# Every second weight block multiplied on the full array in the stages between mixer and FFN

### What does this kernel compute?

```python
y_lru = (gelu(lru_gate) * h) @ w_lru_out
y_sc = (sc_b * causal_dwconv(sc_c * sc_h, sc_conv_w)) @ w_sc_out
merged = sigmoid(g_lru + b_merge[0]) * y_lru + sigmoid(g_sc + b_merge[1]) * y_sc
x = layer_norm(ALPHA * x + merged @ w_mix_out, ln1_g, ln1_b)

q, k, v = heads(x @ w_q), heads(mem @ w_k), heads(mem @ w_v)   # 4 heads of 256
att = softmax(q k^T / 16) @ v                                  # 256 memory tokens
x = layer_norm(ALPHA * x + att @ w_xo, ln2_g, ln2_b)
...
```

### What was edited?

In the 56 tiles between mixer and FFN, the blocks with odd k are multiplied by one matmul of 128 columns; the blocks with even k stay two matmuls of 64 columns. The tiles of the mixer's input and of the FFN keep 64 columns.

```diff
--- before.py
+++ after.py
@@ -509,11 +509,15 @@
                 if n == 1 or n % CH == 0 or n - 1 in LRU_TILES:
                     pe.wait_ge(*loaded("w", n))
 
-            def columns(o, w, rhs, first, last):
-
-                for c in range(0, P, COLS):
-                    ins = mm(o[c:c + COLS], w[:, c:c + COLS], rhs, start=first, stop=last)
+            def columns(o, w, rhs, first, last, cols=COLS):
+
+                for c in range(0, P, cols):
+                    ins = mm(o[c:c + cols], w[:, c:c + cols], rhs, start=first, stop=last)
                 return ins
+
+            def block_columns(n, k):
+
+                return P if N_SCO <= n < N_FFN and k % 2 else COLS
 
             def tile(n, o, rhs, k_wait=None):
 
@@ -521,7 +525,7 @@
                 for k in range(KC):
                     if k_wait:
                         k_wait(k)
-                    last = columns(o, block_of(n, k), rhs[:, k, :], k == 0, k == KC - 1)
+                    last = columns(o, block_of(n, k), rhs[:, k, :], k == 0, k == KC - 1, block_columns(n, k))
                 last.then_inc(tile_done, 1)
 
             def three(o, w, t, first, last):
@@ -628,7 +632,7 @@
                         if c == 0 and k == KC - 1:
                             pe.wait_ge(dg_last, i + 1)
                         last = columns(ps[:, B_FOLD[i], c * N68:(c + 1) * N68], block_of(n, k), dev_gain[:, k, :], k == 0,
-                                       k == KC - 1)
+                                       k == KC - 1, block_columns(n, k))
                     last.then_inc(tile_done, 1)
 
             def normed(i, k):
@@ -650,7 +654,7 @@
                     for e in range(4):
                         for k in range(2):
                             last = columns(ps[:, B_QT[2 * hd + half], e * WIN:(e + 1) * WIN], block_of(n, 2 * e + k),
-                                           q[:, 2 * hd + k, :], k == 0, k == 1)
+                                           q[:, 2 * hd + k, :], k == 0, k == 1, block_columns(n, k))
                     last.then_inc(tile_done, 1)
 
 
```

### What did one profiled run look like?

The page is one execution under the profiler, slowest core; times in us unless marked ns, Lnnn a source line. Parts: engine busy times, 40 slices in busy tenths (PEclk is TensorE's granted clock), DMA queues, the critical chain, the costliest instruction groups (busy, mean ns, idle before and its releaser), DMA issues.

```text
span 345.2 us, 10560 instructions; the slowest of 8 cores (337.8 to 345.2 us)
## 1 busy us (share of the span) xinstructions
PE 281.5 (82%) x4836; PEld 234.3 (68%) x4836; DVE 145.3 (42%) x298; ACT 130.0 (38%) x239; POOL 13.1 (4%) x43
## 2 busy tenths in 40 slices
PE   6774989999797999458786869797687999979862
PEld 6563878888686988458675869797566567647330
DVE  2634458877575785822057123310444021121215
ACT  2614656866565576600117111212145131121300
POOL 0060000000000000000020000000120000000000
PEclk9896999999898999998899889899999999999968
DMA  7999999999999989999999999829999999999901
GB/s 166 346 267 346 337 330 344 335 324 340 340 332 336 291 284 252 304 341 343 327 347 333 346 325 349 285 62 322 293 322 328 341 345 336 349 339 338 349 9 30
DMA packets 15500, 103.82 MB, mean 301 GB/s; under 512 B 1760, under 2 KB 1888, under 8 KB 3552
## 3 DMA queue, kind: packets, MB, share of 16 engines
q1 hardware_dynamic: 14704, 100.00, 87.8%
q10 hardware_dynamic: 752, 3.15, 2.8%
HBM read 102.88 MB, written 0.26 MB: 299 GB/s over the span
## 4 chain that ended last, share of the span: by engine, by line
PE 68%; DMA 15%; issue 11%; SPq 2%; DVE 2%; ACT 1%; DVEq 0%
PE ps L515 35%; DMA ring<-in_stream 15%; PE ps L529 7%; PE ps L530 7%; PE ps L531 7%; PE ps L726 5%; PE ps L708 4%; PE ps L719 1%; SPq L480 1%; PE ps L606 1%; SPq L475 1%; SPq L470 1%; PE ps L756 0%; DVE stats L1251 0%; DVE act L1259 0%
## 5 line engine op out<-in xcount | busy, mean ns | idle before, releaser
L515 PE MATMUL ps<-act,ring 128*64 128x68 f32 x1728 | 60.7, 233 | 20.4 <-issue 20.0
L515 PEld LDWEIGHTS ps<-act,ring 128*64 128x64 f32 x1728 | 58.2, 146 | 23.3 <-issue 22.4
L515 PE MATMUL ps<-xw,ring 128*64 128x68 f32 x1536 | 49.0, 225 | 9.1 <-DMA ring<-in_stream 4.6
L515 PEld LDWEIGHTS ps<-xw,ring 128*64 128x64 f32 x1536 | 47.2, 139 | 12.5 <-DMA ring<-in_stream 7.6
L529 PE MATMUL ps<-x_hi,lw_hi 128*128 128x512 f32 x64 | 26.3, 410 | 3.7 <-DVE lw_lo L1010 3.7
L531 PE MATMUL ps<-x_hi,lw_lo 128*128 128x512 f32 x64 | 25.9, 405 | 0.0
L530 PE MATMUL ps<-x_lo,lw_hi 128*128 128x512 f32 x64 | 25.9, 404 | 0.0
L726 PE MATMUL ps<-ring,hf 128*64 128x256 f32 (+1 forms) x120 | 22.0, 504 | 4.2 <-DMA ring<-in_stream 4.2
L1042 DVE SCALAR_TENSOR_TENSOR u<-ps,par,u 128x511 f32<-128x511 f32 (+2 forms) x24 | 18.0, 749 | 13.9 <-ACT u L865 13.3
L515 PE MATMUL ps<-act,more 128*64 128x68 f32 x448 | 17.1, 237 | 7.6 <-issue 7.6
L708 PE MATMUL ps<-ring,act 128*64 128x512 f32 x88 | 20.6, 593 | 1.9 <-issue 1.9
(11 more groups left out here) (194 smaller groups left out, 434.1 us busy)
## 6 DMA issues: line engine op xcount, KB each, us to landing
ring<-in_stream SPq DMA_DIRECT2D x79, 1024.0 KB, 20.9
more<-in_stream SPq DMA_DIRECT2D x12, 1024.0 KB, 16.9
ring<-in_xt SPq DMA_DIRECT2D x3, 512.0 KB, 8.8
ring<-in_stream SPq DMA_DIRECT2D x2, 512.0 KB, 9.3
ring<-in_gates SPq DMA_DIRECT2D x2, 512.0 KB, 21.7
mem_t<-in_memt ACTq DMA_DIRECT2D x1, 1024.0 KB, 12.0
mem_n<-in_memn ACTq DMA_DIRECT2D x1, 1024.0 KB, 17.8
mask<-in_masks ACTq DMA_DIRECT2D x1, 512.5 KB, 11.3
```

The lines of the kernel that those rows point to most:

```text
L515: ins = mm(o[c:c + COLS], w[:, c:c + COLS], rhs, start=first, stop=last)
```

### How fast was the old version?

| | before |
|---|---|
| median of 3 runs | 344.25 us (343.88 to 345.38) |
| profiled execution, own time | 347.3 us |
| span of its slowest core | 345.2 us |
| spans of the 8 cores | 337.8 to 345.2 us |
| TensorE matmul (PE) busy | 281.5 us, 82% |
| TensorE weight load (PEld) busy | 234.3 us, 68% |
| VectorE (DVE) / ScalarE (ACT) busy | 145.3 / 130.0 us |
| DMA | 103.82 MB, mean 301 GB/s |

### What did the forecast say?

It took the weight stream and TensorE's way through the 40 tiles before the attention as bounds. 9 us there and about 5 us behind the attention, with little FFN slack to give back, made +13 us: 357 us, between 345 and 369.

### Faster or slower?

Change in run time: +41.1%.

The changed kernel takes 487.03 us (median of 4 runs, 486.6 to 488.13) against 344.81 us: a ratio of 1.4112, with a 95% interval of 1.4047 to 1.4178. The forecast was 357 us, with 369 as its upper bound. The direction was right; the size was a tenth of what came.

The account below looks back on a forecast made before the run.

Parts of the forecast that it names:

- The path: Whole kernel: the end moves with when TensorE gets through the 40 tiles before the attention; the FFN gives little back.
- The pauses: In the 40 tiles before the attention: pauses after some 128 records, 3.17 us of issue, should shrink or vanish.
- The pair of blocks: Tiles before the attention: a pair goes from 0.41 to 0.49 us, over 160 pairs +13 us at most, 9 taken.
- The clock: In the 40 tiles before the attention: no clock term; 0.49 us was used for all 160 pairs.
- The rival: Tiles before the attention: switch hidden, pair 0.385 us, TensorE there 4 us earlier, time 340.5 us; chance of faster 0.11.

### Why was the prediction wrong in size?

The main cause: alternating block by block between two 64-column tiles and the full array makes TensorE switch eight times per weight tile. At full clock the switches and the longer full-array blocks raise a tile from about 1.65 us (pauses included) to 2.55 us, measured on a core of the changed kernel before its clock fell. On top of that the clock drops to half for nearly all of the 56 tiles, so that a tile takes 4.21 us. 56 x (4.21 - 2.55) = 93 us of the 142 are the clock, somewhat less for the few tiles at full clock; the rest, less what the FFN gives back, is the full-clock price.

Step by step:

- *The path.* The forecast said that the end moves with TensorE's way through the 40 tiles before the attention, and that the FFN has little to give back. Right: the 40 tiles lost 96.9 us, the 16 behind the attention 44.7, and 6.6 came back.
- *The pauses.* It said that the pauses of some 3 us after each 128 matmul records would go when blocks have fewer and longer records. Right: the chain of the changed kernel has none left there. The guess that they come from instructions arriving too slowly fits, but was not tested by itself.
- *The pair of blocks.* It took 0.125 us for a column block and 0.37 us for a full-array block standing alone, 0.49 us in all, from a lone full-array matmul in the trace before. This step failed: it counted the switch to the full array and put the switch back at nothing. At full clock the parts are 0.119 us, 0.223 us and 0.296 us for the two switches, 0.64 us. In the chain a piece runs from the end of the record before it to its own end, so the lone matmul's 0.37 us hold 0.223 and the way in; the way back lies in the piece behind it, in the trace of the kernel before:

```profile
242.02 0.38 PE ps L515 x7
```

Seven records of a column block, at 30 ns each, are 0.21 us. The other 0.17 us are about the second switch (half of 0.296 is 0.148). The forecast also took 9 us where its own pair price gave 13, for a semaphore wait in the lone matmul; the parts leave no room for one.
- *The clock.* It used 0.49 us for every pair, that is, the full clock throughout, since the matmuls it was taken from ran at full clock; it had no term for another clock. This step failed too, and it was the large miss. The cores of the changed kernel keep full clock for 5 to 13 us and are then granted 0.50, while the matmul engine's busy time is 20.00 us in 20. That stretches everything on the array: the norm's two full-array sums behind a full-array block (four records in the chain) take 0.85 us, where they take 0.45 in the kernel with each tile's four full-array blocks in a row, which kept full clock; and a tile goes from 2.55 to 4.21.
- *The rival.* The other side was a pair of 0.385 us, if the switch were hidden. With a half of each tile on the full array in one run of blocks that price is nearly reached, 1.66 us for four pairs (0.415 us each), and that kernel took 349 us. The number of full-array blocks was not the trouble; with all blocks on the full array the kernel took 354 us.

That the alternation is the cause, and not the full-array blocks, rests on those two kernels: as many full-array blocks with two switches per tile, or twice as many with none, left the clock at 1.00. That the clock is most of the loss rests on a kernel with the change's eight switches and each full-array matmul issued twice: four cores stayed at full clock and ended at 437 to 444 us, four fell to half and ended at 544 to 547 us, all with the same instructions. The four that fell did the 16 tiles behind the attention at full clock.

The Trainium skill, page "TensorEngine Tiling (Array Packing)", section "Key Properties", says that changing the tiling mode, not just the tile, drains TensorE. The 0.296 us for a pair of switches agrees in that a switch costs time; what that time is spent on, no run shows. Had it been counted in full, the sum would have been 0.64 us a pair, and the time some 390 us (an estimate at 2.55 us a tile, between the full-clock cores of a kernel with three pairs of switches per tile, 2.18 us a tile and 363 to 368 us, and those of the kernel with doubled full-array matmuls, 3.44 us a tile and 437 to 444 us): still far below 487.

The Trainium skill, page "TensorE: Matmul & The Clock Gate", section "What's actually happening", says that the clock is set by how busy TensorE has lately been. No run here shows that measure itself: the traces show that the order of the matmuls brings the clock down, and that the profile's busy column is no guide to it, since that column is full at either clock.

What stays open: every run with more switches per time also leaves the array less time for its work, so whether the clock answers to the one or the other is not told apart. Nor is it shown why some cores come out of the mixer at a granted clock of 0.81, or that this made them fall. In the two kernels with such cores (the doubled matmuls, and three pairs of switches per tile) just these fell; in the changed kernel all eight came in at 1.00 and fell all the same. The lower clock of some cores is not the edits' doing alone: the unchanged kernel, run beside these two, had cores 2, 3, 6 and 7 at a mean clock of 0.86 to 0.87 and the others at 0.94 to 0.95. These two kernels ran on one chip, and the three that kept 1.00 (four full-array blocks in a row, all blocks, every fourth block) on another, with no core at 0.81 in the changed tiles. The chip of the changed kernel is not on record, but each of its cores went from 1.00 to 0.50 in the changed tiles and the slowest, followed further, back to 1.00 in the attention, down again in the tiles behind it, and back to nearly 1.00 in the FFN. Whether the three orders that kept 1.00 would keep it on cores that come in at 0.81, no run shows.

### What carries over to other kernels?

Don't alternate between column tiles and the full array block by block: keep blocks of one form together, and count 0.3 us for each way there and back with operands like these. Before a price from a trace is multiplied, ask whether the granted clock of the stretch that it came from will hold under the new order of work. When a stretch is slow with its engine 100% busy, read the clock line beside the busy line first, and look at every core.

### What did the runs show of the hardware?

- A pair of switches between 128 x 64 column tiles and the full array costs 0.296 to 0.297 us at full clock, the same from two kernels with one and two pairs per tile. The tiles with three and four pairs then came out as computed from it (2.18 us against 2.15; 2.55 and, with doubled matmuls, 3.44 us as computed).
- With 68 moving float32 columns, a 128 x 128 block takes 0.223 us on the full array back to back and 0.119 us as two 64-column tiles.
- The granted clock can stand at 0.50 for over 160 us while matmul records fill every microsecond of it (144 to 307 us on the slowest core of the changed kernel).
- Half the clock does not double a switch. The three tile times at 0.50 (4.21, 3.61 and, with doubled matmuls, 5.92 us) make a column block 0.23 us, a full-array block 0.43 and a pair of switches 0.40, an estimate from these times: the matmuls cost 1.9 times as much as at 1.00, the switches 1.3 times. So a changed tile is 1.65 times as long, not twice.
- Cores granted 0.81 in the mixer fell to 0.50 in the alternating tiles, in the same run in which cores granted 1.00 stayed there. They came in neighbouring pairs: 2 and 3 with 6 and 7 in the kernel with doubled matmuls, 0 and 1 with 6 and 7 in the one with three pairs of switches per tile. The Trainium skill, page "TensorE: Matmul & The Clock Gate", section "Seeing it yourself", tells of a peak-current limit at 13/16 (81.2%) that takes a whole die of four cores. The level agrees; the pairs do not, since here half of each die was at it.
